# Outer, own and halo tiles transposed by DMA, and two loads issued at other tiles

## The diff under test

Of the outer tiles, 12 to 111 but for every fourth are transposed by DMA (75 tiles where it was 44), and TensorE does the other 37 (before 68). The 18 own and halo tiles are transposed by DMA out of `hn`, with no transpose on TensorE and no copy on ScalarE. The load of the key and value weights `w_kv` stands behind tile 60's load and not tile 24's; the first three own loads are issued at outer tile 90. ScalarE's first squares no longer all stand before its first copy: it does one, and then up to two more per tile until it is six tiles ahead.

```diff
@@ -179,18 +179,9 @@
...
     d_oblk, d_ident, d_ones, d_wk, d_wkv = sem("d_oblk"), sem("d_ident"), sem("d_ones"), sem("d_wk"), sem("d_wkv")
-    XT0 = 25
-
-    def by_dma(t):
-
-        return t >= XT0 and t % 2 == 1
-
-    def n_made(t):
-
-        return t if t <= XT0 else XT0 + (t - XT0) // 2
-
-    def made_tile(m):
-        return m if m < XT0 else XT0 + 1 + 2 * (m - XT0)
+    XT0 = 12
+    DMA_T = [t for t in range(XT0, NO) if t % 4 != 3]
+    PE_T = [t for t in range(NO) if t not in DMA_T]
 
...
@@ -207,8 +198,8 @@
...
     d_xf = [sem("d_xf%d" % j) for j in range(3)]
-    a_ht = sem("a_ht")
-    a_sq2, v_ms, p_rstd, v_hn, t_tp2 = sem("a_sq2"), sem("v_ms"), sem("p_rstd"), sem("v_hn"), sem("t_tp2")
+    d_ht = [sem("d_ht%d" % j) for j in range(2)]
+    a_sq2, v_ms, p_rstd, v_hn = sem("a_sq2"), sem("v_ms"), sem("p_rstd"), sem("v_hn")
 
...
@@ -221,6 +212,10 @@
...
 
+    def own_hidden(e, q):
+
+        e.wait_ge(d_ht[q % 2], 16 * (q // 2 + 1))
+
     def own_square(e, q):
...
@@ -241,9 +236,15 @@
...
         if q >= 2:
-            e.wait_ge(t_tp2, q - 1)
+            own_hidden(e, q - 2)
         e.scalar_tensor_tensor(out=hn[q % 2], in0=xf[q % 3], scalar=rstd[:, q % 4:q % 4 + 1], in1=g_tile,
                                op0=ALU.mult, op1=ALU.mult).then_inc(v_hn, 1)
+
+    def row_of(q):
+        return NT - 1 if q == 0 else NOWN if q == 1 else 17 - q
+
+    def hT_of(q):
+        return hT_halo[:, :, 0:128] if q == 0 else hT_halo[:, :, 128:256] if q == 1 else hT_tile(17 - q)
 
...
@@ -251,11 +252,15 @@
...
         e.dma_start(out=oblk, in_=const_d[:, cidx["oblk"] * 128:(cidx["oblk"] + 1) * 128]).then_inc(d_oblk, 16)
-        for t in range(XT0, NO, 2):
-            m = (t - XT0) // 2
+        e.wait_ge(v_w, 1)
+        for m, t in enumerate(DMA_T):
             e.wait_ge(d_xr[t % 8], 16 * (t // 8 + 1))
             if m >= 4:
-                e.wait_ge(t_k, t - 7)
+                e.wait_ge(t_k, DMA_T[m - 4] + 1)
+            if t == 90:
+                for q in range(3):
+                    i = row_of(q)
+                    e.dma_start(out=xf[q], in_=x_d[128 * i:128 * (i + 1), :]).then_inc(d_xf[q], 16)
             e.dma_start_transpose(out=xTl[m % 4], in_=xr[t % RX]).then_inc(d_xtl[m % 4], 16)
...
@@ -272,7 +277,7 @@
...
             load_x(s)
-            if s == 24:
+            if s == 60:
                 e.dma_start(out=w_kv, in_=win_v[:, :, C_RK:C_RK + 1536]).then_inc(d_wkv, 16)
...
@@ -295,19 +300,21 @@
...
                          scale=lgrep[:, 4 + h:5 + h]).then_inc(a_exp, 1)
-        for s in range(1, LEAD):
-            square(s)
+        square(1)
+        done = 2
         for t in range(NO):
-            if not by_dma(t):
-                m = n_made(t)
+            if t in PE_T:
+                m = PE_T.index(t)
                 e.wait_ge(t_tp, m + 1)
                 if m >= 3:
-                    e.wait_ge(t_k, made_tile(m - 3) + 1)
+                    e.wait_ge(t_k, PE_T[m - 3] + 1)
                 e.activation(out=xT[m % 3], in_=tpb[m % 2], func=AF.Copy).then_inc(a_xt, 1)
-            if t + LEAD < NO:
-                square(t + LEAD)
-            elif t + LEAD < NO + 3:
-                own_square(e, t + LEAD - NO)
+            while done < NO + 3 and done <= min(t + LEAD, 2 * t + 2):
+                if done < NO:
+                    square(done)
+                else:
+                    own_square(e, done - NO)
+                done += 1
 
...
@@ -397,21 +404,11 @@
...
 
-    def own_transposes(e, q):
-        e.wait_ge(v_hn, q + 1)
-        if q < 2:
-            e.wait_ge(a_xt, n_made(NO))
-        else:
-            e.wait_ge(a_ht, q - 1)
-        for k in range(8):
-            o = e.transpose(out=tpb[q % 2][:, k, :], in_=hn[q % 2][:, 128 * k:128 * (k + 1)], identity=ident)
-        o.then_inc(t_tp2, 1)
-
     def pe_state(e):
...
         for t in range(STEPS):
-            if t < NO and not by_dma(t):
-                m = n_made(t)
+            if t in PE_T:
+                m = PE_T.index(t)
                 e.wait_ge(a_sq, t + 1)
...
@@ -432,13 +429,13 @@
...
                 s = t - 1
-                if by_dma(s):
-                    m = (s - XT0) // 2
+                if s in DMA_T:
+                    m = DMA_T.index(s)
                     e.wait_ge(d_xtl[m % 4], 16 * (m // 4 + 1))
...
                 else:
-                    e.wait_ge(a_xt, n_made(s) + 1)
-                    xTs = xT[n_made(s) % 3]
+                    e.wait_ge(a_xt, PE_T.index(s) + 1)
+                    xTs = xT[PE_T.index(s) % 3]
                 if s == 0:
...
@@ -447,8 +444,6 @@
...
                 o.then_inc(t_k, 1)
-            if t in (NO + 3, NO + 5, NO + 7):
-                own_transposes(e, (t - NO - 3) // 2)
 
...
@@ -459,25 +454,20 @@
...
 
-    def row_of(q):
-        return NT - 1 if q == 0 else NOWN if q == 1 else 17 - q
-
-    def hT_of(q):
-        return hT_halo[:, :, 0:128] if q == 0 else hT_halo[:, :, 128:256] if q == 1 else hT_tile(17 - q)
-
     def sp_own(e):
-        e.wait_ge(v_w, 1)
-        for q in range(NI):
+        def load(q):
             if q >= 3:
...
 
+        for q in range(NI):
+            e.wait_ge(v_hn, q + 1)
+            e.dma_start_transpose(out=hT_of(q), in_=hn[q % 2]).then_inc(d_ht[q % 2], 16)
+            if q + 3 < NI:
+                load(q + 3)
+
     def act_own(e):
-        def hidden(q):
-            e.wait_ge(t_tp2, q + 1)
-            e.activation(out=hT_of(q), in_=tpb[q % 2], func=AF.Copy).then_inc(a_ht, 1)
-
         def keep_state(n):
...
@@ -495,12 +485,9 @@
...
             e.activation(out=JTb[1][:, b, :], in_=Jacc[1][b], func=AF.Copy, scale=gcol[:, b:b + 1]).then_inc(a_jt, 1)
-            if b in (1, 3, 6):
-                hidden([1, 3, 6].index(b))
         own_square(e, 3)
...
         own_square(e, 4)
-        hidden(3)
         for b in range(2):
...
@@ -508,8 +495,6 @@
...
         for q in range(3, NI):
-            if q + 1 < NI:
-                hidden(q + 1)
             key_value(q)
...
@@ -618,7 +603,7 @@
...
             if j == 0:
-                e.wait_ge(a_ht, q + 1)
+                own_hidden(e, q)
             for k in range(8):
...
@@ -646,13 +631,10 @@
...
         state(1)
-        own_transposes(e, 3)
         e.wait_ge(v_jt, 8)
...
         for q in range(3, NI):
-            if q + 1 < NI:
-                own_transposes(e, q + 1)
             project(q, 0)
...
@@ -738,7 +720,9 @@
...
         if u < 2:
-            e.wait_ge(a_ht, NI)
+            e.wait_ge(a_xt, len(PE_T))
+            own_hidden(e, NI - 2)
+            own_hidden(e, NI - 1)
         elif u < 4:
...
@@ -1047,7 +1031,8 @@
...
         scale_keys(1)
-        e.wait_ge(t_tp2, NI)
+        own_hidden(e, NI - 2)
+        own_hidden(e, NI - 1)
         for k in (6, 7):
```

## The computation

```python
def _layer(x, norm_g, w_in, ret_log_decay, q_norm_g, k_norm_g, attn_sink, w_ret_o, w_attn_o, w_out):
    h = _rmsnorm(x, norm_g)
    proj = jnp.einsum('bsd,de->bse', h, w_in)
    rq, rk, rv, rg, aq, ak, av, ag, mr, ma = _split_columns(proj)
    ...
    ret = _group_norm(_bidir_retention(rq, rk, rv, ret_log_decay))
    ...
    y_r = jnp.einsum('bse,ed->bsd', jax.nn.silu(rg) * ret, w_ret_o)
    ...
    att = _window_attention(aq, ak, av, attn_sink)
    y_a = jnp.einsum('bse,ed->bsd', jax.nn.silu(ag) * att, w_attn_o)
    merged = jax.nn.sigmoid(mr) * y_r + jax.nn.sigmoid(ma) * y_a
    return x + jnp.einsum('bsd,de->bse', merged, w_out)
```

## Where the time went without the edit

| | us |
|---|---|
| median of 3 runs | 1284.69 |
| profiled execution, its own time | 1284.16 |
| span of its slowest core | 1282.6 |
| spans of all cores | 1277.1 to 1282.6 |
| PE busy | 1168.0 (91%) |
| DVE busy | 724.2 (56%) |
| ACT busy | 608.2 (47%) |
| POOL busy | 301.6 (24%) |
| software DMA queue (loads that cast), share of 16 engines | 27.5% |
| hardware DMA queue, share of 16 engines | 12.5% |
| J, line 430, busy | 208.2 |
| K, line 447, busy | 211.2 |
| transposes of outer tiles, line 419, busy | 42.3 |
| TensorE waits in line 419 | 21.3 |
| TensorE waits in line 447 | 7.6 |

### Its profile

How to read it: one execution, slowest core, us unless ns; L and a number is a source line. 1 busy time by engine, 2 the same in 40 slices (tenths; PEclk the granted TensorE clock), 3 DMA queues, 4 the chain that set the end, 5 groups by cost and what they waited for, 6 DMA issues and landing times.

```text
span 1282.6 us, 22420 instructions; the slowest of 8 cores (1277.1 to 1282.6 us)
## 1 busy us (share of the span) xinstructions
PE 1168.0 (91%) x7072; PEld 592.1 (46%) x7196; DVE 724.2 (56%) x1512; ACT 608.2 (47%) x932; POOL 301.6 (24%) x331
## 2 busy tenths in 40 slices
PE   1999999999999989988889899987889899989998
PEld 0554444444444444446555544433434444444443
DVE  4455555555555756656746634544566575566333
ACT  4754444444444257645555554434654555555200
POOL 3211111111100013221313214222235344243110
PEclk9999999999999989999999999998999999999999
DMA  9996776677775118214000096400120000003167
GB/s 162 144 155 94 105 115 99 100 107 105 110 115 100 49 51 164 66 23 61 2 1 1 3 140 101 66 1 1 24 43 2 1 2 1 1 1 67 66 207 252
DMA packets 83650, 93.37 MB, mean 73 GB/s; under 512 B 49872, under 2 KB 53200, under 8 KB 83536
## 3 DMA queue, kind: packets, MB, share of 16 engines
q0 software_dynamic: 29008, 52.50, 27.5%
q1 hardware_dynamic: 54528, 39.43, 12.5%
HBM read 124.48 MB, written 8.39 MB: 104 GB/s over the span
## 4 chain that ended last, share of the span: by engine, by line
PE 79%; issue 6%; ACT 6%; DVE 5%; POOL 2%; DMA 2%; DVEq 0%; ACTq 0%; POOLq 0%
PE ps_all L447 15%; PE ps_all L430 14%; PE ps_all L623 5%; PE ps_all L1213 4%; PE ps_all L1694 4%; PE ps_all L1404 4%; PE ps_all L1430 4%; PE ps_all L1439 4%; PE ps_all L875 4%; PE ps_all L861 3%; PE ps_all L1421 3%; PE ps_all L419 2%; PE ps_all L1249 2%; PE ps_all L853 2%; ACT arena L920 2%
## 5 line engine op out<-in xcount | busy, mean ns | idle before, releaser
L447 PE MATMUL ps_all<-arena 128*128 128x512 bf16 x872 | 211.2, 381 | 7.6 <-ACT arena L306 6.4
L430 PE MATMUL ps_all<-arena 128*128 128x512 bf16 x873 | 208.2, 379 | 1.2
L372 DVE TENSOR_TENSOR arena<-ps_all,arena 128x512 bf16<-128x512 f32 x112 | 77.5, 692 | 171.3 <-PE ps_all L447 169.5
L306 ACT ACTIVATE arena<-ps_all 128x1024 bf16<-128x1024 bf16 x68 | 69.6, 1024 | 199.7 <-PE ps_all L419 198.9
L447 PEld LDWEIGHTS ps_all<-arena 128*128 128x128 bf16 x896 | 87.6, 98 | 111.2 <-issue 8.3
L267 POOL DMA_DIRECT2D arena<-x x112 | 59.8, 536 | 315.5 <-PE ps_all L430 230.8
L430 PEld LDWEIGHTS ps_all<-arena 128*128 128x128 bf16 x896 | 85.1, 98 | 91.3 <-issue 0.3
L285 ACT ACTIVATE arena<-arena 128x1024 bf16<-128x1024 bf16 x112 | 117.9, 1053 | 9.6 <-DMA arena<-x 5.7
L1462 ACT ACTIVATE arena<-ps_all 128x1024 bf16<-128x1024 f32 x96 | 97.7, 1022 | 28.4 <-PE ps_all L1375 28.3
L623 PE MATMUL ps_all<-arena 128*128 128x512 bf16 x374 | 89.3, 388 | 3.6 <-ACT arena L479 3.1
L384 DVE SCALAR_TENSOR_TENSOR arena<-ps_all,arena 128x512 f32<-128x512 f32 x112 | 83.4, 745 | 0.0
(11 more groups left out here) (166 smaller groups left out, 1793.6 us busy)
## 6 DMA issues: line engine op xcount, KB each, us to landing
arena<-x POOLq DMA_DIRECT2D x112, 256.0 KB, 10.0
arena<-x SPq DMA_DIRECT2D x34, 512.0 KB, 5.5
arena<-w_in POOLq DMA_DIRECT2D x4, 2048.0 KB, 16.7
out<-arena SPq DMA_DIRECT2D x16, 512.0 KB, 3.8
arena<-w_in POOLq DMA_DIRECT2D x3, 1024.0 KB, 14.6
arena<-w_in POOLq DMA_DIRECT2D x1, 3072.0 KB, 26.0
arena<-w_in POOLq DMA_DIRECT2D x8, 256.0 KB, 11.4
arena<-w_ret_o POOLq DMA_DIRECT2D x1, 2048.0 KB, 19.7
```

The costliest lines, as they stand in the source:

```text
L430: o = e.matmul(banks[PS_J[u % 3]], lhsT=xr[s % RX][:, 128 * b:128 * (b + 1)], rhs=kp[s % RK], start=(j == 0), stop=(j == 7))
L447: o = e.matmul(banks[PS_K[s % 2]], lhsT=xTs[:, k, :], rhs=w_kg[:, k, :], start=(k == 0), stop=(k == 7))
```

## A guess before measuring

The prediction took TensorE to bound the kernel where the change acts. It summed 14.0 (outer stage) + 6.8 (own stage) + 2 (start) - 1 (third own copy) = 22 us saved, predicting 1263 us, range 1255 to 1277.

## Timing with the edit

The edit cost 2.4% of the run time.

The changed kernel takes 1316.12 us (median of 4 runs, 1307.85 to 1320.65), the kernel before 1284.62 us. The ratio is 1.0238 with a 95% interval of 1.0172 to 1.0305: 31.5 us slower. In some executions of either kernel the cores of one die take some per cent longer at a lower clock; the ratio and its interval leave these out. The profiled execution took 1320.65 us, its slowest core 1319.1. The other three executions, 1307.85 to 1318.18 us, had no such core: every mean clock was 0.971 or more.

What follows compares the result with a forecast made beforehand.

Steps and rivals of the forecast that it cites:

- What a transpose costs TensorE: Outer stage: one tile's eight transposes take 0.45 us of TensorE; removing 31 of these saves 14.0 us.
- The step that failed: Outer stage: transposes issued some 17 us ahead, landing in median 5.0, longest 15.7 us, so K should seldom wait.
- The mean share of the DMA engines: Outer stage: share rises from 0.69 at 3.7 us per tile to about 0.84 at 3.5 us.
- The price of a transpose: Outer stage: one transpose takes about 1.6 us of DMA, near its own duration of 1484 ns.
- The weight load: Outer stage, near tile 60: the exception where K may wait for transposes; no size given.
- The named way to slower: Transposes take twice 1.6 us, DMA sets 4.1 us per tile over 100 tiles: about 1318 us; slower by over 2%: 0.07.
- The own stage: Own stage: of 18 transposes, three lie in gaps where TensorE waits for VectorE; the other 15 give 6.8 us.
- The wait of 3.10 us before the first projection: Wait for the third own copy becomes one for a DMA of some 5 us; 1 us taken off.
- The start: Kernel start: K waits 6.36 us for ScalarE's first copy, which now comes earlier; 2 us of it counted.

## Review

### Why the prediction was wrong

The main cause: the changed kernel keeps its ring of four buffers for DMA transposes while three of four tiles go through it, where every second one did. The lead of a transpose falls from 8 tiles (29 us) to 5 or 6 (19 us), and the landings of 20 to 30 us in bursts of loads now stop TensorE. With a ring of eight and nothing else changed the kernel took 1284.41 us against 1309.03 on the same chip, where the kernel before takes 1285.82.

- **What a transpose costs TensorE was right.** The prediction took 0.45 us for each of 31 transposes that leave the outer stage, 14.0 us. Where nothing waits, a tile takes 3.56 us after (151 to 152 weight loads in 30 us, 18 per tile) and 3.67 before (163 to 164, 20 per tile); the difference is the quarter of 0.45 us that it should be.
- **The step that failed** is the one that a transpose, issued some 17 us ahead against a median of 5.0 and a longest of 15.7 us to landing, would let K wait only seldom. It put the longest landing of one core of the kernel before, which had fewer transposes and no weight load over them, against the lead of the new one; in the other seven cores of that same trace the longest was 16.5 to 19.5 us, already about the lead or above it. Landings reached 30.5 us, K waited 21.6 us in the slowest core (14.2 to 28.7 by core), and the waits also lowered the clock: in one core granted 1.00 in the 30 us before the deepest hole and 0.78 in the 30 us with it.
- **The mean share of the DMA engines told little.** The prediction computed 0.84, and from 90 to 210 us 0.79 to 0.90 was measured, by core. But loads go out eight at a time, with 3 MB of weights in one of the bursts. The price of a transpose was somewhat too low too: the hardware queue took 20.9% of 1319.1 us against 12.5% of 1282.6, which is 115.4 us for 49 more transposes, 2.4 us each in this core (1.8 to 2.5 by core, and 1.9 in the mean with the ring of eight) and not 1.6 (the prediction's own rows give 1.7).
- **The weight load** was named as an exception with no price. It is the largest single hole, with TensorE at 14.2 to 21.4 us of work in the 30 us from 210 on in six of eight cores and the clock at 0.77 to 0.83 (the other two have theirs later). But it isn't the cause alone: with the weights in eight pieces the kernel was still slower than before by a ratio of 1.0154, and in the kernel before, with its longer lead, the same late load cost 5.6 us (8.5 in cores 4 to 7), none of it by a wait for a transpose. No run put the weights back behind tile 24 with three of four tiles by DMA.
- **The named way to slower had nearly the time and not the mechanism.** It had DMA engines that set a period of 4.1 us per tile, 1318 us. That it came near the measured 1316.12 is luck. A ring of eight, with the same transposes and loads, ran at 119.4 us of work in 120 with the share at 0.87: the engines had the throughput.
- **The outer stage holds nearly all of the loss.** With only the outer stage changed, and own tiles on TensorE again, cores 4 to 7 took 22.4 us more than with the kernel before; with only the own tiles by DMA (and ScalarE's new first order) 3.2 more, and the whole kernel a ratio of 1.0018, no difference. (Cores 0 to 3 of that chip ran at a lower clock with every kernel, the one before too, and hide part of a loss.)
- **The own stage gave nothing.** Predicted were 6.8 us less 1. The wait of 3.10 us before the first projection, for which the prediction took 1 us off, went away: from the last J to the first projection it is 0.5 us after 3.5. But from first to last projection it took 116.0 to 123.3 us, 112.5 to 115.3 before, and both together are 2.5 us longer in the mean of the cores. The 0.45 us per tile turned into waits of the matmuls that update the state: in core 0 8.9 us for ScalarE, 2.2 for GpSimd and 1.6 for VectorE, 12.7 in all, where it was 7.6 with the transposes still in TensorE's queue. And one or two transposes land only after 13 to 20 us, beside the loads of the next stage's weights (3.2 to 8.8 us of waiting). That those weights delay them is inferred from the order in time; no run took them away.
- **The start** gave what was predicted, about 2 us: the first J starts at 49.0 us in the mean of the cores, before at 50.8. In core 0 it was 0.7 only (49.9 and 50.6), though K starts at 24.3 us and not at 29.7; a wait of 2.6 us for VectorE stands between.

By the Trainium skill, page "DMA: Bandwidth & Descriptors", section "Queues, rings and completion order", each DMA engine goes round between the queues that have work and switches only at the end of a packet. The trace fits that: a transpose is many small packets (49 more of them added 51,744 packets and 12.85 MB to the hardware queue, 1,056 packets each at about 250 bytes), and its time to land goes from 5 to 30 us while the software queue is full of larger ones (52.50 MB in 29,008, about 1,800 bytes). No run shows the order of the packets itself.

Open is the rest of the balance. With the ring of eight the kernel is level with the one before (0.9982, 0.9953 to 1.0011) where 22 us less were predicted. In the mean of its cores the last J starts 3.9 us earlier than in the kernel before, 2.0 of them won at the start, so of the 14.0 us of removed outer transposes only some 2 arrived; the own stage is 1.9 us longer. Its trace puts the loss at the saturated start (slowest core: 25.7 us of work in 60 to 90 us, clock 0.89), at the weight load and behind it (83.7 in 90), and in the own stage; none of these was taken away with the ring of eight in place.

### What to carry to other kernels

When more work goes through a ring, its lead shrinks though its size does not: count the lead in microseconds, number of buffers times the distance between the items, and hold it against the longest landing of all cores under the heaviest burst, not against the median and not against the mean DMA share. A transfer that moves to another place changes the landings of all that it then stands beside. Work taken off an engine in a stage of short steps may only uncover the wait that it covered.

### What the runs showed of the hardware

A DMA transpose of 128 x 1024 bf16 lands in 3.0 us at the least and, with a load of 3 MB beside it, in up to 39.6 us (core 6 of the kernel with the own tiles put back on TensorE). The issue of one held SyncE for up to 18.9 us (core 4 with the ring of eight), where 1.2 to 1.6 is usual.

In two cores of the changed kernel, 0 and 1, the granted clock stood at 0.81 for over 100 us, with TensorE busy throughout; no other core of that execution had this. It had been 1.00 before a first hole near 99 us, and came back after the deep one. Windows of core 0:

```profile
60.00:90.00 30.00, 29.00 (x147) 13.53 (x146) 17.23 (x31) 9.86 (x16) 4.23 (x8) 1.00 1.02 114
130.00:200.00 70.00, 70.00 (x292) 30.26 (x291) 33.94 (x60) 22.03 (x36) 8.46 (x16) 0.81 0.83 106
270.00:300.00 30.00, 30.00 (x152) 14.11 (x151) 18.22 (x33) 12.26 (x20) 4.23 (x8) 1.00 0.91 125
```

A group of eight matmuls takes 2.10 us there, not 1.73, so from 110 to 236 us 60 groups lose 22 us; these two cores are the slowest of this execution, 1319 us against 1286.6 to 1309.0. The level is neither 1.2 nor 2.4 GHz. The page "TensorE: Matmul & The Clock Gate" of the Trainium skill, Part 1, names a peak-current limiter with 13/16 of the clock, 0.81, for a whole die. Here the level is the same, but two cores of four had it. In the profiled execution of the same kernel on another chip (1331.73 us) it was again two, cores 2 and 3, at 0.81 from 90 to 210 us. In the profiled execution of the kernel before no core had it. But one of that kernel's executions without a trace, 1301.18 us, has mean clocks of 0.964 and 0.969 in cores 0 and 1 and 0.983 or more in the others, so it is not shown that the change brings it.

And TensorE stopped in the middle of a group, where no semaphore stands. Timeline of core 3 with the ring of eight:

```profile
54.07 1.89 PE L427 MATMUL ps_all<-arena 128*128 128x512 bf16 x8
55.80 0.81 PE L444 MATMUL ps_all<-arena 128*128 128x512 bf16 x3
66.16 2.29 PE L444 MATMUL ps_all<-arena 128*128 128x512 bf16 x5 [9.55 <-issue]
```

Three of eight matmuls, then 9.55 us of nothing that the profile can name, at the time when the DMA share is highest (1.31 in 30 to 60 us). It comes at this place in some cores of the four kernels with DMA transposes from tile 12 on, whose share in these 30 us is 1.15 or more in every core, and in no core of the kernel before or of the one with the outer stage put back (0.98 to 1.07). That the instructions themselves came late by DMA is a guess; no run tested it.
